# Hybrid mixer and hierarchical MoE layer: expert weights fetched as whole matrices in place of halves

## The edit

The six half transfers per expert become three. `expert_pair` fetches a whole matrix into a slot, 2 MB in runs of 16384 bytes per partition, and is issued when TensorE has used the second half of that slot. There is one semaphore per slot instead of one per half, and ScalarE's casts of both halves of a slot wait for the same one. Casts, subtractions and products stay as they were, each on a half.

```diff
-        e_w = [sem(f"e_w{j}") for j in range(6)]
+        e_w = [sem(f"e_w{m}") for m in range(3)]
...
-            def expert_half(e, j):
-                w, k = ((w_gate, 4), (w_up, 4), (w_down, 2))[j // 2]
+            def expert_pair(e, j):
+                w = (w_gate, w_up, w_down)[j // 2]
                 src = expert_rows(w, e - 1 if j >= 4 else e)
-                h = j % 2
-                m = place(e, j)
-                sp_.dma_start(raw[m].rearrange("p (k n) -> p k n", k=k),
-                              src.rearrange("(p k) n -> p k n", p=P)[:, h * k:(h + 1) * k, :]).then_inc(e_w[m], 16)
+                m = place(e, j) // 2
+                sp_.dma_start(slots[m], src.rearrange("(p k) n -> p (k n)", p=P)).then_inc(e_w[m], 16)
...
                     sp_.wait_ge(wo_ps, 2 * NT)
-                    for j in range(4):
-                        expert_half(0, j)
+                    for j in (1, 3):
+                        expert_pair(0, j)
...
-            for j in range(4, 6):
-                expert_half(1, j)
-            for j in range(4):
+            expert_pair(1, 5)
+            for j in (1, 3):
                 sp_.wait_ge(e_used, nth(0, j))
-                expert_half(1, j)
+                expert_pair(1, j)
             with sp_.Fori(1, NE // 2) as i:
                 for b in range(2):
-                    for j in range(6):
+                    for j in (1, 3, 5):
                         sp_.wait_ge(e_used, 12 * i + (6 * b + j - 7))
-                        expert_half(2 * i + b, j)
-            for j in range(4, 6):
-                sp_.wait_ge(e_used, nth(NE - 1, place(NE, j)))
-                expert_half(NE, j)
+                        expert_pair(2 * i + b, j)
+            sp_.wait_ge(e_used, nth(NE - 1, place(NE, 5)))
+            expert_pair(NE, 5)
...
             def hi(e, j):
                 m = place(e, j)
-                act.wait_ge(e_w[m], 16 * loads(e, j))
+                act.wait_ge(e_w[m // 2], 16 * loads(e, j))
                 nc.scalar.copy(w_hi[m][:, :], raw[m]).then_inc(e_hi, 1)
```

## The computation

```python
D_MODEL = 1024; SEQ = 1024; N_EXPERTS = 32; TOP_K = 2; EXPERT_FF = 512; MOE_BLOCK = 128
# w_gate, w_up: (32, 1024, 512); w_down: (32, 512, 1024), float32
x = x + concat[ RG-LRU(z_A), GLA(z_B), windowed attention(z_C) ] @ W_out
x = x + HierMoE(RMSNorm(x))

def expert_block(args):
    xb, e = args
    hb = jax.nn.silu(xb @ w_gate[e]) * (xb @ w_up[e])
    return hb @ w_down[e]
```

## Baseline

| | |
|---|---|
| median of three runs | 1134.29 us |
| profiled execution | 1133.47 us |
| its span | 1131.7 us |
| TensorE busy | 1021.7 us (90%) |
| VectorE busy | 820.0 us (72%) |
| ScalarE busy | 628.7 us (56%) |
| GpSimd busy | 267.4 us (24%) |
| transfers of the core | 61648 packets, 257.52 MB, mean 228 GB/s |
| queue that carries the weights | 50064 packets, 235.88 MB |

### Profiler output for the unedited kernel

The page is one execution under the profiler, slowest core; times in us unless marked ns, Lnnn a source line. Parts: engine busy times, 40 slices in busy tenths (PEclk is TensorE's granted clock), DMA queues, the critical chain, the costliest instruction groups (busy, mean ns, idle before and its releaser), DMA issues.

```text
span 1131.7 us, 13546 instructions
## 1 busy us (share of the span) xinstructions
PE 1021.7 (90%) x4696; PEld 760.8 (67%) x4696; DVE 820.0 (72%) x899; ACT 628.7 (56%) x753; POOL 267.4 (24%) x257
## 2 busy tenths in 40 slices
PE   5999999999997999638999999999999999999930
PEld 3444755555555888536888888888888888888820
DVE  3143747568876544674998989899899998999835
ACT  3011733343543433214887888787888787787810
POOL 3000004224220222110332322334334233222000
PEclk8999999999998999758999999999999999999975
DMA  6702020000004000606999999999999999999938
GB/s 223 238 1 75 1 75 0 1 1 1 0 2 167 38 38 38 260 9 233 361 384 376 384 378 380 399 387 375 397 377 377 387 386 383 381 389 384 353 142 321
DMA packets 61648, 257.52 MB, mean 228 GB/s; under 512 B 19432, under 2 KB 21496, under 8 KB 37040
## 3 DMA queue, kind: packets, MB, share of 16 engines
q1 hardware_dynamic: 50064, 235.88, 54.5%
q0 software_dynamic: 9360, 17.03, 4.1%
q10 hardware_dynamic: 2192, 4.20, 1.0%
HBM read 248.97 MB, written 25.17 MB: 242 GB/s over the span
## 4 chain that ended last, share of the span: by engine, by line
PE 85%; DVE 7%; DMA 4%; ACT 2%; issue 1%; POOL 1%; SPq 0%; POOLq 0%; DVEq 0%; ACTq 0%
PE bank L1783 31%; PE bank L1793 15%; PE bank L1541 10%; PE bank L1748 8%; PE bank L1533 8%; DMA ring<-assignment_rows 3%; PE bank L1773 3%; PE bank L1805 1%; DVE uc L1080 1%; PE bank L1727 1%; DMA g<-in_norm_g_dram 1%; DVE hT L1001 1%; PE bank L1670 1%; PE bank L1693 1%; PE bank L1839 1%
## 5 line engine op out<-in xcount | busy, mean ns | idle before, releaser
L1288 DVE TENSOR_TENSOR w_lo<-ring,w_hi 128x2048 fp32r<-128x2048 f32 x192 | 436.3, 2290 | 50.9 <-ACT w_hi L895 50.1
L895 ACT CAST w_hi<-ring 128x2048 fp32r<-128x2048 f32 x192 | 367.0, 1914 | 99.0 <-DMA ring<-in_moe_w_up_dram 50.5
L1783 PE MATMUL bank<-w_hi,x_hi 128*128 128x512 f32 x512 | 210.2, 410 | 3.5 <-DVE w_lo L1288 2.1
L1783 PE MATMUL bank<-w_hi,x_lo 128*128 128x512 f32 x512 | 201.9, 394 | 0.0
L1783 PE MATMUL bank<-w_lo,x_hi 128*128 128x512 f32 x512 | 200.8, 392 | 0.0
L1541 PE MATMUL bank<-ring,hT 128*128 128x512 f32 (+1 forms) x384 | 142.8, 529 | 1.0 <-ACT zAV L719 1.0
L1541 PEld LDWEIGHTS bank<-ring,hT 128*128 128x128 f32 x384 | 71.7, 190 | 63.2 <-issue 55.8
L1783 PEld LDWEIGHTS bank<-w_hi,x_hi 128*128 128x128 f32 x512 | 97.0, 189 | 21.9 <-issue 2.5
L1783 PEld LDWEIGHTS bank<-w_hi,x_lo 128*128 128x128 f32 x512 | 96.6, 189 | 21.8
L1783 PEld LDWEIGHTS bank<-w_lo,x_hi 128*128 128x128 f32 x512 | 97.3, 190 | 17.9
L1533 PE MATMUL bank<-hT,ring 128*128 128x512 f32 x192 | 85.0, 605 | 2.5 <-DVE hT L1001 2.5
(11 more groups left out here) (307 smaller groups left out, 1428.0 us busy)
## 6 DMA issues: line engine op xcount, KB each, us to landing
ring<-in_moe_w_gate_dram SPq DMA_DIRECT2D x64, 1024.0 KB, 7.5
ring<-in_moe_w_up_dram SPq DMA_DIRECT2D x64, 1024.0 KB, 7.3
ring<-in_moe_w_down_dram SPq DMA_DIRECT2D x64, 1024.0 KB, 7.5
late<-in_x_dram SPq DMA_DIRECT2D x16, 512.0 KB, 6.9
ring<-assignment_rows SPq DMA_DIRECT2D x16, 512.0 KB, 6.0
ring<-in_w_in_dram SPq DMA_DIRECT2D x3, 2048.0 KB, 13.0
ring<-in_w_out_dram SPq DMA_DIRECT2D x2, 2048.0 KB, 8.3
xn_scratch<-zG SPq DMA_DIRECT2D x8, 512.0 KB, 2.6
```

Source lines behind the costliest of these rows:

```text
L895: nc.scalar.copy(w_hi[m][:, :], raw[m]).then_inc(e_hi, 1)
L1288: V.tensor_tensor(w_lo[m][:, :], raw[m], w_hi[m][:, :].bitcast(F32), ALU.subtract).then_inc(e_lo, 1)
L1783: last = M(bank[bk][:, :], l[b][:, xk], w[j][:, wk], start=(kk == 0 and n == 0), stop=(kk == KD - 1 and n == 2))
```

## Timing with the edit

The kernel now needs 7.6% more time.

The changed kernel takes 1218.93 us (median of 4, 1217.57 to 1221.19) against 1134.34 us for the kernel before: ratio 1.0758, 95% interval 1.0733 to 1.0782, slower. The loss of 84.6 us is far over the predicted 18. An execution more than 1.5% above the quickest of its kernel counts as a slow run, and the medians, ratios and differences in this document are those of the other executions.

What follows compares the result with a forecast made beforehand. TensorE was taken to bound the expert stage at 17.8 us per expert; landing of about 8 plus 10.3 us made the loop about 18.35, 0.6 more for some 30 experts, +18: 1152 us, 8 times in 10 between 1134 and 1174.

Steps and rivals of the forecast that it cites:

- the predicted 18: Expert stage: the loop at about 18.35 us against 17.8 costs 0.6 us for each of some 30 experts, +18 us.
- No work taken from any engine, and less lookahead: Expert stage: TensorE, ScalarE and VectorE keep their work; first halves are issued one half-product later and casts await all 2 MB.
- 1.55 us of slack for the first half: First gate half before the change: cast and subtraction ended at 811.43, TensorE needed it at 812.98.
- The landing time of about 8 us: 2 MB pair from issue to landing: 6.0 us for 2.3 MB at 381 GB/s plus 2 us for start and completion.
- a slower loop drains the queue: Expert-stage transfers: the slower loop drains the queue, so landing falls from 8.9 us to about 8.
- The other 10.3 us of the loop: From landing to next issue: cast 1.9, subtraction 2.3, signals 0.2, half-product 2.7, second half with its transposes 3.2 us.
- The strongest way to the other side: Expert stage: longer runs need fewer packets, land in 7.4 us, TensorE never stalls, 1133 us; within 0.2% had 0.18.

## Afterwards

### Why the prediction had the cause right and the size wrong

**The main cause.** A matrix is requested only when its second half has been used, and no cast starts before all 2 MB are there. This closes a loop that is longer than TensorE's own 17.76 us per expert: landing of the transfer, cast, subtraction, two half-products, next request. In the changed kernel it measures 20.28 us, the average of 28 loops between the gate requests at 562.37 and 1130.1 us; 2.52 us more in each of 28 are 70.6 us of the 84.6. In the kernel before, SyncE requested the second gate halves of the same two experts at 552.3 us (the pair of issues starts at 549.13 and lasts 3.54, the second of them 0.33) and at 1049.9 us. So some 10 us were lost ahead of these loops and 4 us behind them, and what made these was not followed up.

That the loop sets the pace is shown by the changed kernel with each cast cut short, by 1.29 us: it took 1182.45 us, where the changed kernel measured beside it took 1212.95. That the late request and the joint wait, and not the new transfer, make most of the loss is shown by two 1 MB transfers of the old kind issued together late, with both casts waiting for both: 1185.72 us, against 1130.91 for the kernel before. These 55 us are about two thirds of the loss; the rest, some 27 us, comes with the new transfer.

**No work taken from any engine, and less lookahead: right.** The prediction said that the change takes work from no compute engine and costs only lookahead, so that TensorE waits once for every expert. With the halves issued late but each cast waiting for its own, the kernel took 1153.39 us; with early issue and only the joint wait, 1156.28. Either alone already costs something. The prediction had found 1.55 us of slack for the first half; the late issue puts its request 3.2 us later, and the joint wait, in the stretch that was read before, lets its cast start at 810.04 in place of 807.11 us. The costs of the two, 22 and 25 us, and the 55 us of both together agree nearly within the uncertainty of the times.

**The landing time of about 8 us: the term that was mis-sized.** The prediction made the loop the landing time plus 10.3 us. It first had 8.9 us of landing, and then took it down to 8 because a slower loop drains the queue: 6.0 us for the bytes at the full rate of the kernel before, and 2 us for start and completion. On the 28 loops the landing took 9.18 us on average (8.0 to 11.0), which is 1.2 us more per expert, or some 36 us. The kernel before already had transfers of 2 MB outside the expert stage, and by their medians they did not land within 8 us either (KB each, median us to landing):

```profile
ring<-in_w_in_dram SPq DMA_DIRECT2D x3, 2048.0 KB, 13.0
ring<-in_w_out_dram SPq DMA_DIRECT2D x2, 2048.0 KB, 8.3
```

The sum passed over what a queue that runs dry costs. These stretches of the changed kernel surround one landing (stretch, length, each engine, granted clock, share of the transfer engines, GB/s):

```profile
802.00:803.00 1.00, 0.56 (x5) 0.32 (x3) 1.00 (x1) 1.00 (x2) 0.40 (x1) 1.00 0.29 115
...
807.00:808.00 1.00, 1.00 (x7) 0.86 (x6) 1.00 (x2) 1.00 (x2) 0.98 (x2) 1.00 1.07 459
808.00:809.00 1.00, 1.00 (x6) 0.78 (x6) 1.00 (x1) 1.00 (x2) 1.00 (x1) 1.00 0.79 324
809.00:810.00 1.00, 1.00 (x6) 0.83 (x5) 1.00 (x2) 0.89 (x2) 0.40 (x1) 1.00 0.63 221
810.00:811.00 1.00, 1.00 (x6) 0.84 (x5) 1.00 (x1) 0.00 (x0) 0.76 (x1) 1.00 0.16 66
811.00:812.00 1.00, 1.00 (x6) 0.81 (x6) 1.00 (x2) 0.17 (x1) 1.00 (x1) 1.00 1.11 246
```

The gate transfer was issued at 802.29 and landed at 811.81; the one behind it was issued at 810.10. The share is 0.29 as it begins and falls to 0.16 before it ends: its last packets finish with most engines idle, as nothing is queued behind them. In the kernel before, three half transfers were under way at once, and from 802 to 812 us the share was 1.00. These are its rows, and below them the changed kernel's for the stage:

```profile
802.00:812.00 10.00, 10.00 (x48) 8.25 (x47) 10.00 (x8) 8.39 (x7) 5.29 (x3) 1.00 1.00 367
600.00:1000.00 400.00, 400.00 (x1896) 330.68 (x1895) 361.89 (x224) 324.20 (x271) 129.77 (x90) 1.00 0.99 385
```

```profile
600.00:1000.00 400.00, 367.05 (x1668) 292.93 (x1667) 324.13 (x200) 279.38 (x240) 148.84 (x80) 0.99 0.89 341
```

So an average rate from a full queue was used for a queue that empties. The rate fell from 385 to 341 GB/s because the transfers were asked for later: with the shorter cast the same transfers moved 356 GB/s. The step that a slower loop drains the queue and so shortens the landing failed here: the queue did drain, and the landing took 9.18 us. The starts and tails above and the rows of the experts that are moved in the same stretch are the likely reason; how much each adds was not measured apart, so this part of the account is not shown.

The Trainium skill, DMA: Bandwidth & Descriptors, section on the anatomy of one DMA, fits 2.0 us plus the bytes at 436 GB/s to transfers issued from GpSimd; for 2.1 MB that is an estimate of 6.8 us. The changed kernel's transfers are issued from SyncE, and the fastest landing in the stage took 7.9 us and the median 9.2, so the measurement decides. The same page's rules for kernel authors advise to issue a transfer early and to wait for it late. The kernel that only issues late agrees, with 22 us lost.

**The other 10.3 us of the loop: 0.5 us too small.** Between landing and the next issue the chain has 10.8 us: the first half-product after a stall takes 3.02 us, not 2.72, and the issue some 0.27 us of SyncE's own steps. That is 15 us over 30 experts. The sum had taken the half-product as it runs in a full stage.

**TensorE's clock: a term left out.** After some stalls the granted clock fell for a short stretch to the lower of its levels, 1.2 of 2.4 GHz. One such stretch of the changed kernel, by engine and on the chain of waits; its mean granted clock is 0.83:

```profile
875.00:885.00 10.00, 7.81 (x30) 6.07 (x29) 7.96 (x5) 6.96 (x7) 1.22 (x1) 0.83 0.77 306
```

```profile
875.19 2.30 DVE w_lo L1284
877.49 0.04 issue
877.54 4.59 PE bank L1779 x12
882.12 0.44 PE bank L1801 x4
882.56 2.77 PE bank L1779 x12
```

Twelve products took 4.59 us instead of 3.02, after TensorE had stood still for 2.19 us until the subtraction ended. Five of the 28 loops show this, 8.4 us in all, 0.3 us per expert. Most stalls have no such stretch behind them: from 600 to 1000 us TensorE waited 23 times, up to 3.4 us, and three of the five lie there. The loop then adds up: 9.18 + 10.8 + 0.3 = 20.28 us.

**The strongest way to the other side**, landing in 7.4 us by fewer packets: not seen. None of the changed kernel's landings in the stage was under 7.9 us. Fewer packets gave back nothing that shows; with the 2 MB transfer replaced by two halves issued at the same late moment the kernel was about 27 us faster by the medians. Whether this is the run of 16384 bytes or the single transfer is open, and so is its exact size: the two kernels ran on two chips, and two executions of the one with halves took 1204.72 and 1208.62 us.

### What to carry to other kernels

Where a buffer is refilled only after its use, write down the loop from request over landing and preparation to the next request, and compare it with the bound of the busiest engine; a request that comes late and a wait that covers more bytes both lengthen it (22 and 25 us here, and 55 us together). Take the landing time for that loop from transfers of the same size into a queue that is not full, where the trace has some, and not from bytes over the mean rate of a queue that is always full, and add the slower products that follow stalls. A full engine (TensorE 100% of the stage) does not mean that the transfers have room: here the first half had 1.55 us of slack in 17.76.

### What the runs showed of the hardware that was not expected

- Transfers to 64 partitions moved bytes at 62% of the rate. With each 2 MB matrix fetched as two transfers of 64 partitions, with the same bytes and rows of 16384 bytes, the transfer engines were 98% busy at 208 GB/s, against 337 GB/s at 89% with 128 partitions in the changed kernel on the same chip, and the kernel took 1614.27 us in place of 1212.95. The Trainium skill, DMA: Bandwidth & Descriptors, rules for kernel authors, says that two transfers to disjoint partition halves serialize on the same engines and advises one of 128 partitions; the trace agrees with the advice, and the price here was 401 us.
- In that kernel TensorE was granted 0.82 of its clock over 600 to 1000 us, where it was busy 284 of 400 us with waits before its products, and the kernel before had 1.00.
